# Eight value slabs of the memory tokens as one block ahead of the conv slabs, in a one-layer hybrid decoder on eight cores

## Chip, cores and metric

The kernel runs on the 8 cores of one Trainium2 chip. All cores run the same program on their own rows. The metric is the device time of one execution in microseconds (us), taken on the slowest core.

## The reference, cut to what matters

One decoder layer: a token mixer (input projections, a layer norm on v, a chunked spatial gate, a short convolution, two gated branches, an output projection), then cross-attention into 256 memory tokens, then a squared-ReLU MLP and a final RMSNorm. The part of the program that the change moves computes the values of the memory tokens; around it stand the spatial gate and the convolution.

```python
def mem_kv(mem, g_mem, w_k, w_v):
    mn = rmsnorm(mem, g_mem)
    k = (mn @ w_k).reshape(n, N_MEM, X_HEADS, X_HEAD_DIM)
    v = (mn @ w_v).reshape(n, N_MEM, X_HEADS, X_HEAD_DIM)
    return k, v

def layer(...):
    u, v, bg, cg, xin, ga, gb = jnp.split(rmsnorm(x, g) @ w_in, IN_SPLITS, axis=-1)
    v = layernorm(v, ln_v_g, ln_v_b)
    y_a = chunk_spatial_gate(u, v, w_spatial, b_spatial)
    conv, conv_state = causal_dwconv(cg * xin, conv_prev, conv_w)
    y_b = bg * conv
    merged = sigmoid(ga) * (y_a @ w_branch_a) + sigmoid(gb) * (y_b @ w_branch_b)
    h = x + merged @ w_mix_out
    h = h + cross_attn(rmsnorm(h, norm_x_g), k_mem, v_mem, w_q, w_x_out)
    h = h + square(relu(rmsnorm(h, norm_mlp_g) @ w_up)) @ w_down
```

Each core has 1024 prompt tokens and 128 sample tokens, and the 256 memory tokens of its sequence. The memory values are an output too (`mv`): each core stores the 128 rows that are its own.

## The kernel before

**Slabs.** All weights come as slabs of 128 partitions x 4096 elements, f32 in HBM and bf16 in SBUF, so a slab is 1024 KB when landed. They go into the tile `wbuf`, which has three slots (NB = 3), filled in rotation. `slab_order` lists the slabs in the order of their use, each with the PE unit that reads it last. GpSimd (POOL in the rows) issues each load at L574 as soon as that last unit of the slot's previous slab is done: a slab is never requested more than three slabs ahead.

**Orders written out by hand.** `pe_order`, `act_order` and `dve_order` give the units of TensorE (PE), ScalarE (ACT) and VectorE (DVE) as lists. Each engine works its list strictly in order, and counts its units in one semaphore (`pe_unit`, `act_op`, `dve_op`); a wait is always for a named unit of another list. SyncE (SP) issues the stores to HBM, also in a fixed order.

**Stages around the change.** First the value stage: units x and v compute the v projection of the tokens (L626, L637) into `vraw` (in the tile M). ACT normalises its nine token tiles in units vn (L1039), and DVE applies gain and bias in units lg, lf, lb (L1214, L1217, L1224, L1228), which write Y (in the tile BIG). Beside this the sum of squares of the memory tokens is made (units ms, mb), ending in the ACT copy mbc (L1079).

Then the conv stage, in the order of the list `CXBU`: slab cx c has units C and I (two of 48 matmuls of 384 columns, L605), slab bu c has units B, Z and U. Z (L671) applies the spatial gate's matrix to Y and needs lb of all nine tiles before its first run: `if c == 0: e.wait_ge(dve_op, DVE["lb", 8])`.

**The memory values.** Slab V s (weights `w_v`) holds 256 of the 2048 value columns. Unit V(s, mt) (L720) multiplies one half mt of the memory tokens, mnT (in the tile Z), with it: 16 matmuls of 256 columns into the PSUM bank `mb[mt]`. ACT then runs three operations for each slab: Vb(s, 0) scales bank 0 into the tile `Vb` (L1088), Vo(s) scales bank 0 into the staging tile `kst` (L1094), Vb(s, 1) scales bank 1. SP stores `kst` to `mv` (L526), 128 KB. There is one `kst`, and so

```python
elif kind == "Vo":
    s = u[1]
    if s:
        e.wait_ge(kst_out, 16 * s)
```

makes Vo(s) wait until the store of slab s - 1 has landed. In the kernel before, the table `V_AFTER` puts V 0 after the units of cx1 and the others each after one bu slab. The banks `mb` are shared with Z: V(s) waits for the DVE reads z01 and z2 of the Z before it, and Z(c) waits for Vb(c, 1).

After the conv stage follow the gate stage (slabs GA, GB, K, AB), the output projection, the attention by heads, and the MLP.

Of the kernel before, what the change touches and what calls it, by code (L numbers as in the profile page):

```python
# [32 lines left out]
PRODS = (2, 5, 1, 4, 3, 7, 6)  # L33


V_AFTER = {"cx1": 0, "bu0": 1, "bu1": 2, "bu2": 3, "bu3": 4, "bu4": 5, "bu5": 6, "bu6": 7}

CXBU = ["cx0", "cx1"] + [n for c in range(6) for n in ("bu%d" % c, "cx%d" % (c + 2))] + ["bu6", "bu7"]


def pe_order():

    o = [("x", k) for k in range(KC)]
    for s in range(3):
        for ti in range(9):
            if s or ti >= 7:
                o.append(("v", s, ti))
            if (s, ti) == (1, 3):
                o += [("rb", 0, 0), ("rb", 0, 1)]
            if (s, ti) == (1, 5):  # L50
                o.append(("rb", 0, 2))
            if s == 2 and ti < 4:
                o.append(("ms", ti))
            if (s, ti) == (2, 7):
                o.append(("mb",))
    for n in CXBU:
        c = int(n[2])
        o += [("C", c), ("I", c)] if n[:2] == "cx" else [("B", c), ("Z", c), ("U", c)]
        if n in V_AFTER:
            o += [("V", V_AFTER[n], 0), ("V", V_AFTER[n], 1)]  # L60
    for jj in range(8):
        j = 2 * jj
        o += [("GA", j), ("GA", j + 1), ("GB", j), ("GB", j + 1), ("K", j), ("K", j + 1)]
# [55 lines left out]
def act_order():  # L119

    o = [("sq", 0, k) for k in range(KC)] + [("rs", 0)]
    for s in range(3):
        for ti in range(9):
# [6 lines left out]
                o.append(("msq", {(1, 5): 0, (1, 7): 1, (2, 1): 2, (2, 3): 3}[s, ti]))  # L130
            if (s, ti) == (2, 4):
                o.append(("mrs",))
    o += [("mbc",), ("lnsq",)] + [("vn", ti) for ti in range(9)]
    for c in range(8):
        o += [(n, c) for n in ("cs", "t0", "t0s", "pl", "pss")]
        if c:
            o += [("Vb", c - 1, 0), ("Vo", c - 1), ("Vb", c - 1, 1)]
    o += [("Vb", 7, 0), ("Vo", 7), ("Vb", 7, 1)]
    for jj in range(8):
        j = 2 * jj  # L140
        o += [("sg", j, 0), ("sg", j + 1, 0), ("sg", j, 1), ("sg", j + 1, 1)]
# [22 lines left out]
def dve_order():  # L164
# [6 lines left out]
    def tiles(*ts):  # L171
        return [(n, t) for t in ts for n in (("lg", "lb") if t < 8 else ("lg", "lf", "lb"))]
# [4 lines left out]
    for n in CXBU:  # L177
        c = int(n[2])
        if n[:2] == "cx":
            a, b = cx(c)  # L180
            if c == 0:
                o += tiles(0, 1) + a + tiles(2, 3) + b + tiles(4)
            elif c == 1:
                o += a + tiles(5, 6) + b + tiles(7, 8)
            else:
                o += a + b
        else:
            o += [(m, c) for m in ("yb", "z01", "z2", "zr", "zs", "zrs", "ya")]
    for jj in range(8):
# [49 lines left out]
def slab_order():  # L239


    o = [(("v", s), "w_vx", s, ("v", max(s - 1, 0), 8)) for s in range(4)]
    for n in CXBU:
        c = int(n[2])
        if n[:2] == "cx":
            o.append((("cx", c), "w_cx", c, ("I", c)))
        else:
            o.append((("bu", c), "w_bu", c, ("U", c)))
        if n in V_AFTER:
            s = V_AFTER[n]  # L250
            o.append((("V", s), "w_v", s, ("V", s, 1)))
    for jj in range(8):
        o += [(("GA", jj), "w_ga", jj, ("GA", 2 * jj + 1)), (("GB", jj), "w_gb", jj, ("GB", 2 * jj + 1)),
              (("K", jj), "w_k", jj, ("K", 2 * jj + 1)), (("AB", jj), "w_ab", jj, ("BB", 2 * jj + 1))]
    o += [(("mix", s), "w_mix", s, ("mix", 2 * s + 1)) for s in range(8)]
    o += [(("q", 0, i), "w_q", i, ("q", 0, 2 * i + 1)) for i in range(2)]
    for h in range(1, 4):
        o += [(("q", h, i), "w_q", 2 * h + i, ("q", h, 2 * i + 1)) for i in range(2)]
        o += [(("xo", h - 1, i), "w_xo", 2 * (h - 1) + i, ("xo", h - 1, 8 * i + 7)) for i in range(2)]
    o += [(("xo", 3, i), "w_xo", 6 + i, ("xs", 1)) for i in range(2)]  # L260
    for fg in range(4):
        o += [(("up", fg, i), "w_up", 8 * fg + i, ("up", fg, 2 * i + 1)) for i in range(8)]
        o += [(("down", fg, i), "w_down", 8 * fg + i, ("dm", fg, i, 6)) for i in range(8)]
    return o
# [37 lines left out]
def build_program():  # L302
# [69 lines left out]
    with es:  # L372
# [134 lines left out]
        def _(e):  # L507
# [11 lines left out]
                e.dma_start(out=dst, in_=src).then_inc(const_in, 16)  # L519
            e.dma_start(out=lng.unsqueeze(1), in_=lnv[0:1, :].partition_broadcast(P)).then_inc(lnv_in, 16)  # L520
            e.dma_start(out=lnb.unsqueeze(1), in_=lnv[1:2, :].partition_broadcast(P)).then_inc(lnv_in, 16)
            e.wait_ge(dve_op, DVE["lf", 8])
            e.dma_start(out=chunkv_o[:, :], in_=vraw[:, 8, :]).then_inc(chunkv_out, 16)
            for s in range(8):
                e.wait_ge(act_op, ACT["Vo", s])
                e.dma_start(out=mv_o[:, s * 256:(s + 1) * 256], in_=kst).then_inc(kst_out, 16)  # L526
            e.wait_ge(act_op, ACT["pss", 7])
            e.dma_start(out=convp_o[:, :, :], in_=pl[:, :, :]).then_inc(conv_out, 16)
            e.dma_start(out=convs_o[:, :, :, :], in_=pss).then_inc(conv_out, 16)
# [53 lines left out]
        def _(e):  # L583
# [32 lines left out]
            for u in pe_order():  # L616
# [36 lines left out]
                elif kind in ("C", "I"):  # L653
                    a = take_set(u)
# [9 lines left out]
                elif kind == "Z":  # L664

                    c = u[1]
                    if c == 0:
                        e.wait_ge(dve_op, DVE["lb", 8])
                    e.wait_ge(act_op, ACT["Vb", c, 1])
                    for ti in range(8):  # L670
                        m = e.matmul(mb[ti // 4][:, (ti % 4) * P:(ti % 4 + 1) * P], lhsT=Y[:, c, ti * P:(ti + 1) * P],  # L671
                                     rhs=WsT[:, 0, c // 2, :], start=True, stop=True)
# [38 lines left out]
                elif kind == "V":  # L711
                    s, mt = u[1], u[2]
                    wb = slab(("V", s))
                    if s:
                        e.wait_ge(dve_op, DVE["z01" if mt == 0 else "z2", s - 1])
                    else:
                        e.wait_ge(act_op, ACT["mbc",])
                        e.wait_ge(dve_op, DVE["mn", 3])
# [937 lines left out]
```

## Time and profile before

| | us |
|---|---|
| median of three runs | 2285.48 |
| fastest, slowest of them | 2284.09, 2584.56 |
| the profiled execution, its own time | 2284.13 |
| its span, core 3 (the slowest of 8; the fastest has 2268.2) | 2281.9 |
| PE busy | 2173.5 |
| DVE busy | 956.0 |
| ACT busy | 329.6 |
| POOL busy | 148.9 |

All rows below are of core 3. Times are counted from the first instruction of the span. A matmul's busy time holds its way through the array, so neighbouring ones overlap; the pace is read from start to start. In a timeline row the first number is the start, the second the length of the whole run of equal instructions, and the brackets at its end hold the idle time before it and who ended it. "POOLq" and "SPq" are the DMA queues of GpSimd and SyncE. Line numbers are those of the kernel before; the same lines stand at numbers lower by five to eight in the changed one.

### The profile page before, as it was taken

How to read it: one execution, taken by the hardware profiler on the slowest of the kernel's cores; microseconds unless marked ns; L12 is line 12 of the kernel's file. 1: busy time of each engine (PE TensorE's matmuls, PEld its weight loads, DVE VectorE, ACT ScalarE, POOL GpSimd, SP SyncE). 2: the span in 40 equal slices, each digit the busy share in tenths (PEclk: the TensorE clock that was granted, in tenths of full speed). 3: DMA queues.
4: the chain of work that ended last, by engine and by line, in shares of the span. 5: the costliest groups of instructions: out<-in, count | busy, mean ns of one | idle time of the engine just before them, and what ended most of it. 6: DMA issues, size and time to landing. Idle time of an engine off the chain costs nothing.

```text
span 2281.9 us, 37147 instructions; the slowest of 8 cores (2268.2 to 2281.9 us)
## 1 busy us (share of the span) xinstructions
PE 2173.5 (95%) x15758; PEld 1419.4 (62%) x15758; DVE 956.0 (42%) x1061; ACT 329.6 (14%) x488; POOL 148.9 (7%) x284
## 2 busy tenths in 40 slices
PE   4999999999999999989999899999999999999994
PEld 2656666666666666556565566776677667766783
DVE  1273433222222221125336423762277227732676
ACT  2620110101110122111112411001100110011110
POOL 0000000000000000112221000000000000000000
PEclk8999999999999999999999999999999999999997
DMA  8645555454454595589999343443344433434444
GB/s 202 145 86 95 91 102 92 86 92 80 81 91 77 92 227 117 90 130 159 150 152 152 52 75 71 69 84 58 72 75 75 74 64 69 83 65 75 75 75 166
DMA packets 51280, 226.17 MB, mean 99 GB/s; under 512 B 6192, under 2 KB 8624, under 8 KB 32304
## 3 DMA queue, kind: packets, MB, share of 16 engines
q0 software_dynamic: 40320, 189.06, 49.0%
q1 hardware_dynamic: 10800, 34.75, 4.6%
q8 instruction: 128, 2.10, 0.4%
q14 instruction: 32, 0.26, 0.0%
HBM read 400.63 MB, written 12.20 MB: 181 GB/s over the span
## 4 chain that ended last, share of the span: by engine, by line
PE 87%; DMA 6%; DVE 3%; issue 2%; ACT 1%; POOL 0%; DVEq 0%; SPq 0%; ACTq 0%; POOLq 0%
PE PS L605 60%; PE PS L950 18%; DMA Z<-xT 2%; PE PS L637 2%; DMA wbuf<-w_mix 1%; DMA UW<-cv 1%; PE PS L720 1%; PE PS L708 1%; PE PS L869 1%; DMA rbc<-ck 1%; DVE BIG L1533 1%; PE PS L758 1%; PE PS L781 1%; DMA rbc<-cv 1%; PE PS L626 1%
## 5 line engine op out<-in xcount | busy, mean ns | idle before, releaser
L605 PE MATMUL PS<-BIG,wbuf 128*128 128x384 bf16 (+1 forms) x3840 | 635.4, 327 | 1.2 <-ACT UW L1079 1.2
L605 PE MATMUL PS<-Z,wbuf 128*128 128x384 bf16 x3648 | 602.5, 328 | 0.0
L605 PEld LDWEIGHTS PS<-BIG,wbuf 128*128 128x128 bf16 x3840 | 375.7, 98 | 253.7 <-issue 3.2
L605 PEld LDWEIGHTS PS<-Z,wbuf 128*128 128x128 bf16 x3648 | 356.8, 98 | 236.5 <-issue 5.8
L950 PE MATMUL PS<-M,wbuf 128*128 128x288 bf16 x2048 | 261.3, 286 | 7.9 <-DVE BIG L1513 7.5
L950 PEld LDWEIGHTS PS<-M,wbuf 128*128 128x128 bf16 x2048 | 200.0, 98 | 59.9 <-issue 9.3
L605 PE MATMUL PS<-M,wbuf 128*128 128x384 bf16 x1344 | 228.5, 326 | 4.9 <-DVE BIG L1381 1.9
L1462 DVE SCALAR_TENSOR_TENSOR UW<-PS,rbc 128x1152 f32<-128x1152 f32 x64 | 86.9, 1357 | 323.0 <-PE PS L605 314.0
L950 PE MATMUL PS<-UW,wbuf 128*128 128x288 bf16 x1536 | 199.8, 286 | 0.0
L1128 ACT ACTIVATE M<-UW 128x1152 bf16<-128x1152 f32 x64 | 74.4, 1163 | 755.2 <-DVE UW L1462 755.2
L605 PEld LDWEIGHTS PS<-M,wbuf 128*128 128x128 bf16 x1344 | 127.3, 97 | 86.1 <-issue 6.8
L950 PEld LDWEIGHTS PS<-UW,wbuf 128*128 128x128 bf16 x1536 | 149.7, 98 | 37.5
L1381 DVE TENSOR_TENSOR BIG<-PS,BIG 128x1152 f32<-128x1152 f32 x64 | 86.6, 1357 | 142.8 <-PE PS L605 141.6
L1340 DVE TENSOR_TENSOR Z<-PS,rbc 128x1152 f32<-128x1152 f32 x32 | 43.4, 1358 | 197.8 <-PE PS L605 197.8
L1517 DVE TENSOR_TENSOR BIG<-PS,BIG 128x1152 f32<-128x1152 f32 x64 | 86.9, 1358 | 53.0 <-PE PS L950 52.6
L1513 DVE TENSOR_TENSOR BIG<-BIG,PS 128x1152 f32<-128x1152 f32 x64 | 86.7, 1354 | 13.9 <-PE PS L950 9.9
L1521 DVE TENSOR_TENSOR BIG<-PS,BIG 128x576 f32<-128x576 f32 x96 | 72.8, 758 | 33.4 <-PE PS L950 27.4
L1084 ACT ACTIVATE Z<-Z 128x1152 f32<-128x1152 f32 x32 | 37.2, 1163 | 340.7 <-DVE Z L1340 340.6
L1348 DVE TENSOR_TENSOR Z<-PS,Z 128x1152 f32<-128x1152 f32 x32 | 43.4, 1358 | 76.1 <-PE PS L605 76.1
L626 PE MATMUL PS<-wbuf,BIG 128*128 128x512 bf16 x112 | 35.0, 465 | 30.0 <-DVE BIG L1155 16.2
L1395 DVE CAST M<-PS 128x1152 bf16<-128x1152 f32 x12 | 16.3, 1358 | 94.9 <-PE PS L605 94.9
L990 ACT ACTIVATE UW<-BIG 128x1152 bf16<-128x1152 f32 (+1 forms) x32 | 35.5, 1110 | 121.5 <-DVE BIG L1381 112.2
(185 smaller groups left out, 1325.9 us busy)
## 6 DMA issues: line engine op xcount, KB each, us to landing
wbuf<-w_up POOLq DMA_DIRECT2D x32, 1024.0 KB, 8.5
wbuf<-w_down POOLq DMA_DIRECT2D x32, 1024.0 KB, 9.1
UW<-ck POOLq DMA_DIRECT2D x45, 256.0 KB, 10.1
UW<-cv POOLq DMA_DIRECT2D x45, 256.0 KB, 9.3
Z<-xT SPq DMA_DIRECT2D x16, 577.0 KB, 10.2
BIG<-xT SPq DMA_DIRECT2D x16, 576.0 KB, 34.7
y<-BIG SPq DMA_DIRECT2D x16, 576.0 KB, 4.9
wbuf<-w_cx POOLq DMA_DIRECT2D x8, 1024.0 KB, 9.5
```

The lines of the kernel that those rows point to most:

```text
L605: m = e.matmul(a[:, t, 0:w], lhsT=wb[:, k0 + k, col:col + P], rhs=src[:, k0 + k, t * NW:t * NW + w], start=(k == 0), stop=(k == nk - 1))
L626: e.matmul(vb_of(0, ti), lhsT=X[:, k, ti * P:(ti + 1) * P], rhs=wb[:, k, :], start=(k == 0), stop=(k == KC - 1))
L637: m = e.matmul(vb_of(s, ti)[:, 0:n], lhsT=X[:, k, ti * P:(ti + 1) * P], rhs=wb[:, k, :], start=(k == 0), stop=(k == KC - 1))
L950: mm = e.matmul(out[:, hf, :], lhsT=wt[:, c, :], rhs=rhs[c][:, hf * TQ:(hf + 1) * TQ], start=(first and c == 0), stop=(c == 7), skip_group ...
L1128: e.activation(out=H[:, h_of(j), :], in_=tu, func=AF.Square).then_inc(act_op, 1)
L1340: e.tensor_tensor(out=t3(G[:, q, :]), in0=acc_of(src)[:, :, 0:NW], in1=t3(rbc[:, 0:TO]), op=ALU.mult).then_inc(dve_op, 1)
L1348: e.tensor_tensor(out=t3(G[:, q, :]), in0=acc_of(src)[:, :, 0:NW], in1=t3(G[:, q, :]), op=ALU.mult).then_inc(dve_op, 1)
L1381: e.tensor_tensor(out=t3(R[:, k, :]), in0=acc_of(src)[:, :, 0:NW], in1=t3(R[:, k, :]), op=ALU.add).then_inc(dve_op, 1)
L1462: e.scalar_tensor_tensor(out=t3(tu), in0=acc_of(("up", fg, j))[:, :, 0:NW], scalar=0.0, in1=t3(rbc[:, 0:TO]), op0=ALU.max, op1=ALU.mult).t ...
L1513: e.tensor_tensor(out=diag, in0=diag, in1=twice(pair["b" if i == 2 else "c"]), op=ALU.subtract).then_inc(dve_op, 1)
L1517: e.tensor_tensor(out=o, in0=twice(pair["b" if i == 4 else "c"]), in1=o, op=ALU.add).then_inc(dve_op, 1)
L1521: e.tensor_tensor(out=o, in0=pair["d" if i == 6 else "a"], in1=o, op=ALU.add).then_inc(dve_op, 1)
```

## The change

All eight V slabs are used in one block between the value stage and the conv stage. The lists of PE, ACT, DVE and the slabs are rewritten for it: ACT spreads the nine vn over the first four V slabs, DVE does all nine tiles before its first conv work, and SP's eight stores of `kst` come ahead of the store of `chunkv`. V(s, 0) now waits for Vo(s - 1) and V(s, 1) for Vb(s - 1, 1); Z(c) waits for z2(c - 1). No instruction is added or removed.

```diff
-V_AFTER = {"cx1": 0, "bu0": 1, "bu1": 2, "bu2": 3, "bu3": 4, "bu4": 5, "bu5": 6, "bu6": 7}
...
+    o += [("V", s, mt) for s in range(8) for mt in range(2)]
     for n in CXBU:
         c = int(n[2])
         o += [("C", c), ("I", c)] if n[:2] == "cx" else [("B", c), ("Z", c), ("U", c)]
-        if n in V_AFTER:
-            o += [("V", V_AFTER[n], 0), ("V", V_AFTER[n], 1)]
...
-    o += [("mbc",), ("lnsq",)] + [("vn", ti) for ti in range(9)]
+    o += [("mbc",), ("lnsq",)]
+    for s in range(8):
+        o += [("vn", ti) for ti in ((0, 1, 2), (3, 4), (5, 6), (7, 8))[s]] if s < 4 else []
+        o += [("Vb", s, 0), ("Vo", s), ("Vb", s, 1)]
     for c in range(8):
         o += [(n, c) for n in ("cs", "t0", "t0s", "pl", "pss")]
-        if c:
-            o += [("Vb", c - 1, 0), ("Vo", c - 1), ("Vb", c - 1, 1)]
-    o += [("Vb", 7, 0), ("Vo", 7), ("Vb", 7, 1)]
...
             if c == 0:
-                o += tiles(0, 1) + a + tiles(2, 3) + b + tiles(4)
-            elif c == 1:
-                o += a + tiles(5, 6) + b + tiles(7, 8)
-            else:
-                o += a + b
+                o += tiles(*range(9))
+            o += a + b
...
     o = [(("v", s), "w_vx", s, ("v", max(s - 1, 0), 8)) for s in range(4)]
+    o += [(("V", s), "w_v", s, ("V", s, 1)) for s in range(8)]
...
-        if n in V_AFTER:
-            s = V_AFTER[n]
-            o.append((("V", s), "w_v", s, ("V", s, 1)))
...
-            e.wait_ge(dve_op, DVE["lf", 8])
-            e.dma_start(out=chunkv_o[:, :], in_=vraw[:, 8, :]).then_inc(chunkv_out, 16)
             for s in range(8):
                 e.wait_ge(act_op, ACT["Vo", s])
                 e.dma_start(out=mv_o[:, s * 256:(s + 1) * 256], in_=kst).then_inc(kst_out, 16)
+            e.wait_ge(dve_op, DVE["lf", 8])
+            e.dma_start(out=chunkv_o[:, :], in_=vraw[:, 8, :]).then_inc(chunkv_out, 16)
...
-                    e.wait_ge(act_op, ACT["Vb", c, 1])
+                    if c:
+                        e.wait_ge(dve_op, DVE["z2", c - 1])
+                    else:
+                        e.wait_ge(act_op, ACT["Vb", 7, 1])
...
-                        e.wait_ge(dve_op, DVE["z01" if mt == 0 else "z2", s - 1])
+                        e.wait_ge(act_op, ACT["Vo", s - 1] if mt == 0 else ACT["Vb", s - 1, 1])
```

TensorE, from the end of cx1 to V 1 in the kernel before (L720 are the V units, L605 the conv units and L671 is Z):

```order
L605 MATMUL PS<-BIG,wbuf 128x386
L720 MATMUL PS<-wbuf,Z 128x256 x32
L605 MATMUL PS<-BIG,wbuf 128x384 x48
L671 MATMUL PS<-UW,BIG 128x128 x8
L661 MATMUL PS<-UW,BIG 128x128
L605 MATMUL PS<-BIG,wbuf 128x384 x48
L720 MATMUL PS<-wbuf,Z 128x256 x32
```

TensorE, from the last tiles of the value stage to the first conv unit in the changed kernel (L629 is the value stage, L693 the unit mb, L715 the V units, L597 the conv units):

```order
L629 MATMUL PS<-wbuf,BIG 128x256 x64
L693 MATMUL PS<-UW,ones_f 128x256
L629 MATMUL PS<-wbuf,BIG 128x256 x16
L715 MATMUL PS<-wbuf,Z 128x256 x256
L597 MATMUL PS<-BIG,wbuf 128x384 x2
L597 MATMUL PS<-BIG,wbuf 128x386
```

The 256 matmuls of the eight V slabs, which stood in pieces of 32, now stand in one row ahead of the first conv unit.

ScalarE, from mbc to the second Vo in the kernel before (L1079 is mbc, L1039 are the vn, L1049 to L1064 the conv stage's copies, L1088 is Vb and L1094 Vo):

```order
L1079 COPY UW<-PS 128x256 [waits pe_unit]
L1032 ACTIVATE st<-st 128x9 [waits dve_op]
L1039 ACTIVATE M<-M,st 128x1024 [waits act_op,dve_op]
L1039 ACTIVATE M<-M,st 128x1024 x8
L1049 COPY Z<-UW 128x16x2 [waits const_in,dve_op]
L1054 ACTIVATE Z<-Z,cw 128x1024 [waits dve_op]
L1059 ACTIVATE Z<-Z,cw 128x128 [waits act_op]
```

ScalarE, at the same place in the changed kernel (L1074 is mbc, L1034 are the vn, L1083 is Vb and L1089 Vo):

```order
L1074 COPY UW<-PS 128x256 [waits pe_unit]
L1027 ACTIVATE st<-st 128x9 [waits dve_op]
L1034 ACTIVATE M<-M,st 128x1024 [waits act_op,dve_op]
L1034 ACTIVATE M<-M,st 128x1024 x2
L1083 ACTIVATE UW<-PS,st 128x256 [waits pe_unit]
L1089 ACTIVATE Z<-PS,st 128x256
L1083 ACTIVATE UW<-PS,st 128x256 [waits pe_unit]
L1034 ACTIVATE M<-M,st 128x1024 x2
L1083 ACTIVATE UW<-PS,st 128x256 [waits pe_unit]
L1089 ACTIVATE Z<-PS,st 128x256 [waits kst_out]
```

Three vn stand ahead of the first Vb and Vo now, and each later Vo, with its wait for the store before it (`kst_out`), follows three ACT operations or five behind the one before, where formerly a whole pair of conv slabs lay between two of them.

GpSimd's loads of slabs in the kernel before, from the last value slab on:

```order
L574 DMA wbuf<-w_vx 128x4096
L574 DMA wbuf<-w_cx 128x4096 [waits pe_unit] x2
L574 DMA wbuf<-w_v 128x4096 [waits pe_unit]
L574 DMA wbuf<-w_bu 128x4096 [waits pe_unit]
L574 DMA wbuf<-w_v 128x4096 [waits pe_unit]
L574 DMA wbuf<-w_cx 128x4096 [waits pe_unit]
```

And in the changed kernel:

```order
L566 DMA wbuf<-w_vx 128x4096
L566 DMA wbuf<-w_v 128x4096 [waits pe_unit] x8
L566 DMA wbuf<-w_cx 128x4096 [waits pe_unit] x2
L566 DMA wbuf<-w_bu 128x4096 [waits pe_unit]
L566 DMA wbuf<-w_cx 128x4096 [waits pe_unit]
```

The eight loads of `w_v` now follow one another, with no load of a conv slab among them.

## Rows read from the trace of the kernel before

**Rows 1.** The page: the span, and its first part for PE, DVE, ACT, POOL

```profile
span 2281.9 us, 37147 instructions; the slowest of 8 cores (2268.2 to 2281.9 us)
...
PE 2173.5 (95%) x15758; PEld 1419.4 (62%) x15758; DVE 956.0 (42%) x1061; ACT 329.6 (14%) x488; POOL 148.9 (7%) x284
```

**Rows 2.** Busy time by stretch: us, PE, PEld, DVE, ACT, POOL, PEclk, DMA share, GB/s

```profile
150.00:160.00 10.00, 7.78 (x48) 4.41 (x45) 8.99 (x9) 1.94 (x8) 0.53 (x1) 1.00 1.00 171
160.00:170.00 10.00, 8.76 (x50) 5.07 (x51) 4.57 (x6) 0.00 (x0) 0.00 (x0) 0.83 0.31 93
...
300.00:350.00 50.00, 50.00 (x331) 31.44 (x330) 21.65 (x29) 5.61 (x16) 1.69 (x4) 1.00 0.51 90
```

**Rows 3.** Timeline of PE around the end of the value stage and the first Z

```profile
103.84 0.34 PE L691 MATMUL PS<-ones_b,UW 128*128 128x1 bf16 x8 [2.03 <-ACT UW L1072]
...
114.61 31.79 PE L605 MATMUL PS<-BIG,wbuf 128*128 128x384 bf16 x192 [1.19 <-ACT UW L1079]
146.24 3.65 PE L720 MATMUL PS<-wbuf,Z 128*128 128x256 bf16 x32
149.73 8.05 PE L605 MATMUL PS<-BIG,wbuf 128*128 128x384 bf16 x48
161.24 0.68 PE L671 MATMUL PS<-UW,BIG 128*128 128x128 bf16 x8 [3.47 <-DVE BIG L1228]
...
161.83 9.62 PE L605 MATMUL PS<-BIG,wbuf 128*128 128x384 bf16 x48
```

**Rows 4.** Timeline of DVE: the first and the last operation on the nine tiles

```profile
118.75 1.22 DVE L1214 TENSOR_TENSOR M<-M,Z 128x1024 f32<-128x1024 f32 x1 [1.44 <-ACT M L1039]
...
160.29 0.69 DVE L1228 CAST BIG<-M 128x1024 bf16<-128x1024 f32 x1
```

**Rows 5.** Timeline of ACT: mbc, the nine vn, and two of the Vo

```profile
114.25 0.37 ACT L1079 COPY UW<-PS 128x256 f32<-128x256 f32 x1
...
117.41 10.30 ACT L1039 ACTIVATE M<-M,st 128x1024 f32<-128x1024 f32 x9 [0.97 <-DVE st L1207]
...
194.57 0.46 ACT L1094 ACTIVATE Z<-PS,st 128x256 f32<-128x256 f32 x1
...
387.15 0.47 ACT L1094 ACTIVATE Z<-PS,st 128x256 f32<-128x256 f32 x1
```

**Rows 6.** Timeline of POOL: issues of slab loads

```profile
113.96 0.53 POOL L574 DMA_DIRECT2D wbuf<-w_v  x1 [18.95 <-PE PS L637]
...
146.94 0.53 POOL L574 DMA_DIRECT2D wbuf<-w_v  x1 [15.29 <-PE PS L605]
150.43 0.53 POOL L574 DMA_DIRECT2D wbuf<-w_cx  x1 [2.97 <-PE PS L720]
...
191.30 0.53 POOL L574 DMA_DIRECT2D wbuf<-w_cx  x1 [15.29 <-PE PS L605]
...
385.48 0.53 POOL L574 DMA_DIRECT2D wbuf<-w_ga  x1 [15.75 <-PE PS L605]
388.97 0.53 POOL L574 DMA_DIRECT2D wbuf<-w_gb  x1 [2.97 <-PE PS L720]
```

**Rows 7.** Issues 113:115, 146.5:147.5, 150:151, then stores 194:196, 387.5:388 (count, KB, us to landing)

```profile
wbuf<-w_v POOLq DMA_DIRECT2D x1, 1024.0 KB, 8.7
...
wbuf<-w_v POOLq DMA_DIRECT2D x1, 1024.0 KB, 10.9
...
wbuf<-w_cx POOLq DMA_DIRECT2D x1, 1024.0 KB, 12.3
...
mv<-Z SPq DMA_DIRECT2D x1, 128.0 KB, 6.0
...
mv<-Z SPq DMA_DIRECT2D x1, 128.0 KB, 12.6
```

**Rows 8.** The page's third part: the queue of the slab loads

```profile
q0 software_dynamic: 40320, 189.06, 49.0%
```

**Rows 9.** Timeline of PE in the first stage, after a long idle time

```profile
58.11 3.15 PE L626 MATMUL PS<-wbuf,BIG 128*128 128x512 bf16 x7 [5.93 <-DVE BIG L1155]
```

## The prediction

> **What bounds the kernel now.** I read the page first: PE is busy for 2173.5 of 2281.9 us, DVE for 956.0, ACT and POOL far less [rows 1]. So a change of order costs or gains only what it does to PE's idle time and to its clock. Next I cut the span into stretches. From the second conv slab pair on PE is busy 50.00 of 50 us at a granted clock of 1.00, and the DMA engines are at 0.51 [rows 2]: nothing waits there, and slabs are asked for well ahead. Then I read PE's timeline at the two seams of the stage [rows 3]. There the reader should see three things. The conv stage starts at 114.61, after 1.19 us of idle time that ended with the copy mbc. A V slab takes 149.73 - 146.24 = 3.49 us of PE, 1.75 for each of its two units. And the first Z stands still for 3.47 us, until DVE has cast the last tile; the 48 matmuls after it take 9.62 us where 48 equal ones had taken 8.05, and the granted clock of that stretch is 0.83 against 1.00 [rows 2]. The low level of 1.2 GHz after the stall costs 1.57 us on top.
>
> **What the change takes away.** DVE's tile work runs from 118.75 to 160.98 now, because conv work lies between the tiles [rows 4]. In the block it has only tiles to do: 9 tiles at about 2.4 us, with the cast and the extra addition about 24 us, so it ends near 143 if ACT keeps ahead. ACT does: nine vn take 10.30 us [rows 5]. As the first Z now comes after the block and after C0, I0, C1, I1 and B0, its wait ends long before. Both the stall and its low clock go: -3.47 - 1.57 = -5.0 us. What is late next there is nothing: the first conv units follow work that is done.
>
> The waits of V on z01 and z2 and of Z on Vb cost nothing before (PE has no gap in the stretch at 300 to 350) and cost nothing now. The 28 us of V matmuls are only moved. In the conv stage that is left, C, I, B and U follow each other without V between them. A slab there still keeps PE for some 16 us and is asked for more than 30 us ahead, so it arrives in time. DVE had 21.65 us of work in 50 there [rows 2]; without the V slabs that is the same work in about 45, still half idle. I put both at nothing. SP's store of chunkv, now behind the eight stores of kst, is waited for only in the gate stage, over 200 us later: nothing.
>
> **What the change adds: a block that consumes slabs faster than they come.** Before, a V slab of 3.49 us lay between slabs of 16 us. In the block one follows the other, and three things feed it.
>
> First, its start. V(0, 0) waits for mbc, the same copy of 114.25 to 114.62 that ended the wait of C0 [rows 3, 5], so it starts at about 114.6 and V 0 is done at 118.1. The slab of V 1 was loaded in the value stage, but V(1, 0) waits for Vo 0, and this stands behind three vn on ACT. A vn takes 10.30 / 9 = 1.14 us, the first starts at 117.41: they end at 120.8, Vb and Vo follow, Vo 0 ends near 121.7. PE idles for 3.6 us.
>
> Second, the store. Vo(s) waits for the landing of the store of Vo(s - 1), and V(s + 1, 0) waits for Vo(s). Such a store took 6.0 us when one slab was in flight (Vo at 194.57, a slab issued at 191.30) and 12.6 us when two were (Vo at 387.15, slabs issued at 385.48 and 388.97) [rows 5 to 7]. A round is then Vo 0.46 + wake and issue about 0.3 + store 6.0 + wake 0.2 = about 7.0 us, with PE working for 3.5 of them. I take the 6.0, and say below what 12.6 would do.
>
> Third, the slabs. A lone slab lands 8.7 us after its issue [rows 7]. The queue of the slabs was busy for 49.0% of 2281.9 us with 189.06 MB [rows 8]; a slab has 1.049 MB, so it takes 1118 x 1.049 / 189.06 = 6.2 us of all 16 engines, and 2.5 are delay. Two that overlap: issued at 146.94 and 150.43, the second landed 12.3 us after its issue [rows 6, 7], at about 163.3 with the issue's own 0.5; from 150.0 (first issue, 0.5, 2.5) that is 13.3 us for two, 6.6 each. So slabs cannot come faster than one in 6.2 to 6.6 us, almost the round of the store. Slot by slot, the load for V(s + 3) starts 0.7 us after V(s) (rows 3 and 6 give 149.73 and 150.43) and may take 12.3 + 0.5: V 5's end is what frees the slot of cx0.
>
> Now the sum, with rounds of 7.0 us. Vo 0 ends at 121.7, Vo 6 at 121.7 + 6 x 7.0 = 163.7; V 7 runs from 163.8 to 167.3. V 5 runs from 149.8 to 153.3, so the load of cx0 is issued at 154.0 and lands by 166.8. C0 starts at 167.3. Without any wait it would start at 114.6 + 8 x 3.49 = 142.5. Stalls: 24.8 us. The idle time ahead of V 7 is about 3.5 us, like the one that lowered the clock before the first Z (after 2.03 us at 103.84 no loss was seen), and I add one such loss at the end of the block, 1.6 us. The losses inside the block are hidden: V(s, 0) may take 3.5 instead of 1.75 us and still be done before the store lands.
>
> Sum: +24.8 + 1.6 - 5.0 = +21.4 us on the profiled execution's own 2284.13, which makes 2305.5. That execution is 1.35 us (0.06%) below the median of the runs, 2285.48; I forecast 2306.
>
> **The unknown costs from both sides.** No row shows slabs back to back, nor a store among them. If the store is never the last (it lands in 3 us), the bound is the slot: 0.7 + 0.5 + 8.7 + 3.5 = 13.4 us for three slabs, 4.5 each, if the engines could give it, which their 6.2 forbids. 4.5 would give -15 and a total of +6. 6.2 gives -5, so +16.6. If each store takes the 12.6 us seen beside two slabs, a round is 13.6 us and C0 comes 6 x 6.6 = 40 us later: +61. But long rounds leave the engines idle, a slab in 6.2 of 13.6 us, and then a store is again beside one slab or none. So the ends lie apart, and I take the value near the lower one.
>
> **A rule weighed.** At 161.24 a gap of 3.47 us was followed by 9.62 us in place of 8.05, and at 58.11, after 5.93 us, seven matmuls of 512 columns took 3.15 us, the pace of 1.2 GHz [rows 3, 9]. The Trainium skill, "TensorE: Matmul & The Clock Gate", section "HAM oscillation — how this bites in real kernels", describes kernels whose compute per weight tile is shorter than the wait for the next one, so that every tile starts at the low clock. By that rule this block would run at 1.2 GHz throughout; by the rows alone only its longer gaps cost. What this would do here is rival 3, worked out from rows.
>
> **Rivals.**
> 1. *Slabs and stores overlap better.* Rounds of 5.5 us: for it speaks that the DMA engines were only at 0.51 and that a 6.0 us store may owe its time to the slab beside it; against it the 6.2 us of engine time. -9 us: 2297.
> 2. *Stores queue behind two slabs.* Loads are issued about once a round, and each takes longer than a round, so two are in flight often. Rounds of 9 us: +12, 2318. With all at 13.6 us: 2345. This is the way to more than 2%: that needs rounds above 7.0 + (2331 - 2306) / 6 = 11.2 us. Against it: it slows itself, as said.
> 3. *The low clock holds through the block.* A slab then takes 7.0 us of PE, V 1 to V 7 run without a gap from 121.8 to 170.8, C0 starts 3.5 us later and its first matmuls are slow as already counted: about +25, 2309 to 2312. Against it: gaps vanish, and with them the cause.
> 4. *Cover holds* (the other side: not slower). The -5.0 at the first Z is real; if slabs and stores come as fast as PE needs them, only the 3.6 us ahead of V 1 is paid: 2282.7. It decides from rounds under 3.5 + (5.0 - 3.6) / 6 = 3.7 us. Nothing in rows 7 and 8 lets a slab come so often; only that loads of the value stage may have got ahead speaks for it, and the trace has only two slots ahead.
>
> **How the numbers follow.** Forecast (rounds of 6.6 to 7.6 us) 0.52; rival 1 0.18; rival 2 0.17, of which 0.04 beyond 2%; rival 3 0.08; rival 4 0.05. About 2% is also what a measurement of this kernel can tell from no change: 45.7 us, so slower by that is 0.04, faster by it 0.01 for what I have not seen, within it 0.95. The likeliest case alone spans 2302 to 2312. The range must reach into rivals 1 and 2: 2293 (rounds of about 4.8) to 2328 (rounds of about 10.7).
>
> **What would show it right or wrong.** In the changed kernel's profile: no wait of the first Z, and a granted clock of 1.00 there. The first conv matmul near 167 instead of 114.61. PE busy about half of 118 to 167, V slabs starting every 7 us or so, with the waits ended by ACT's Vo (itself released by the store) or by a slab's landing, and DMA share near 0.9. After C0 no gap until the gate stage, which begins 21 us later than before. If V slabs start every 5 us, or the conv stage has gaps of its own, the forecast is wrong; if the block's waits all end with slabs and stores land in 3 us, the number may hold but the second term was not the pacer.

## The result, and the profile after

The changed kernel takes 2310.72 us (median of four runs, 2306.81 to 2311.67) where the kernel before takes 2284.67 (median of three, 2284.09 to 2285.48): a ratio of 1.0111, with a 95% interval of 1.0094 to 1.0129. That is +26.0 us, slower, but by less than 2%. The forecast was 2306. Some runs fall into a slower state, in which the cores of one die or of both show a lower clock (2584.56 us for one of the kernel before), and no time below is taken from such a run.

The rows below are of core 4, the slowest one now. Its block begins at 110.32, not at 114.61 as on core 3 before; the cores differ by some microseconds in the first stage, so lengths are compared and not moments. The page's head and its first part, as in [rows 1]:

```profile
span 2308.8 us, 37128 instructions; the slowest of 8 cores (2294.9 to 2308.8 us)
...
PE 2178.8 (94%) x15739; PEld 1422.3 (62%) x15758; DVE 956.0 (41%) x1061; ACT 330.6 (14%) x488; POOL 148.9 (6%) x284
```

PE is busy for 5.3 us more, though no matmul was added (some now run at the low clock, as the next rows show); the rest of the 26.9 us between the two spans is idle time. Where it lies, the timeline of PE shows (L715 are the V units, L597 the conv units, L666 is Z), as in [rows 3]:

```profile
110.32 3.65 PE L715 MATMUL PS<-wbuf,Z 128*128 128x256 bf16 x32 [1.45 <-DVE st L1173]
117.22 6.53 PE L715 MATMUL PS<-wbuf,Z 128*128 128x256 bf16 x32 [3.25 <-ACT Z L1089]
126.31 5.32 PE L715 MATMUL PS<-wbuf,Z 128*128 128x256 bf16 x32 [2.56 <-ACT Z L1089]
134.84 3.65 PE L715 MATMUL PS<-wbuf,Z 128*128 128x256 bf16 x32 [3.21 <-ACT Z L1089]
141.63 3.65 PE L715 MATMUL PS<-wbuf,Z 128*128 128x256 bf16 x32 [3.14 <-ACT Z L1089]
150.13 5.32 PE L715 MATMUL PS<-wbuf,Z 128*128 128x256 bf16 x32 [4.86 <-ACT Z L1089]
157.21 3.65 PE L715 MATMUL PS<-wbuf,Z 128*128 128x256 bf16 x32 [1.75 <-ACT Z L1089]
170.08 5.72 PE L715 MATMUL PS<-wbuf,Z 128*128 128x256 bf16 x32 [9.22 <-ACT Z L1089]
175.63 39.68 PE L597 MATMUL PS<-BIG,wbuf 128*128 128x384 bf16 x240
215.15 0.61 PE L666 MATMUL PS<-UW,BIG 128*128 128x128 bf16 x8
```

The reader is to see that each V slab is preceded by idle time, and from V 1 on each of these seven waits ends with ACT's L1089, which is Vo; none ends with the landing of a slab. In the last two rows the conv units and Z follow without any bracket: the 3.47 us of [rows 3] are gone. The columns of [rows 2], for a stretch inside the block and for one in the conv stage:

```profile
118.00:167.00 49.00, 27.35 (x190) 20.97 (x187) 18.60 (x16) 13.13 (x22) 3.17 (x6) 0.85 0.86 149
...
215.00:225.00 10.00, 10.00 (x68) 6.16 (x67) 5.27 (x8) 0.00 (x0) 0.53 (x1) 1.00 0.09 19
```

What held Vo shows in ACT's timeline, as in [rows 5]:

```profile
116.62 0.46 ACT L1089 ACTIVATE Z<-PS,st 128x256 f32<-128x256 f32 x1
...
125.69 0.47 ACT L1089 ACTIVATE Z<-PS,st 128x256 f32<-128x256 f32 x1 [4.33 <-DMA mv<-Z]
...
149.52 0.47 ACT L1089 ACTIVATE Z<-PS,st 128x256 f32<-128x256 f32 x1 [5.41 <-DMA mv<-Z]
...
169.46 0.47 ACT L1089 ACTIVATE Z<-PS,st 128x256 f32<-128x256 f32 x1 [9.78 <-DMA mv<-Z]
```

On this core Vo 1 to Vo 6 all wait for the store to `mv` (on core 2, Vo 2 and Vo 3 find their store already landed). The chain that ended last is in the same place a pure relay: store 8.46, 7.89, 6.16, 7.88, 6.45 and 12.24 us, with one Vo of 0.5 us between each two. From Vo 0 to Vo 6 it takes 169.46 - 116.62 = 52.8 us, 8.8 a round on this core; on the eight cores 7.9 to 9.1, in the mean 8.3. The slabs came in time. Three issues of slab loads, then the time to landing of the last two of them and of the longest store (rows as in [rows 6, 7]):

```profile
145.82 0.53 POOL L566 DMA_DIRECT2D wbuf<-w_v  x1 [6.26 <-PE PS L715]
156.00 0.53 POOL L566 DMA_DIRECT2D wbuf<-w_cx  x1 [9.64 <-PE PS L715]
161.40 0.53 POOL L566 DMA_DIRECT2D wbuf<-w_cx  x1 [4.88 <-PE PS L715]
```

```profile
wbuf<-w_cx POOLq DMA_DIRECT2D x1, 1024.0 KB, 10.5
wbuf<-w_cx POOLq DMA_DIRECT2D x1, 1024.0 KB, 11.2
...
mv<-Z SPq DMA_DIRECT2D x1, 128.0 KB, 12.2
```

The store was issued at 157.1 beside the load of 156.00, and the load of 161.40 joined them: one store beside two slabs, as at 387.15 of [rows 5, 6]. The first seven stores of all eight cores say the same. With about one slab load in flight over their time (0.8 to 1.2 on the average) 24 of them took 5.4 us in the mean, with 1.2 to 1.6 in flight 24 took 8.9, and with more five took 11.0.

DVE's last tile work stands at 141.41 (in [rows 4] it was at 160.29), 34 us ahead of the first conv unit:

```profile
141.41 0.69 DVE L1223 CAST BIG<-M 128x1024 bf16<-128x1024 f32 x1
```

One table of all cores, worked out from their timelines, carries the rest. "Block" is the time from the first V matmul to the first conv matmul; "K" is the start of the first K unit in the gate stage, and "end" the span. All are means of the eight cores of one profiled execution, in us.

| kernel | block | K | end |
|---|---|---|---|
| before | none | 434.3 | 2275.6 |
| changed | 61.1 | 461.8 | 2301.5 |
| eight staging tiles | 51.3 | 452.7 | 2296.0 |
| the same, one store | 48.0 | 448.8 | 2290.6 |
| small slabs | 37.9 | 440.0 | 2279.6 |
| small slabs, eight staging tiles | 36.5 | 437.9 | 2279.8 |
| V units doubled | 57.6 | 458.3 | 2300.5 |
| vn behind Vb and Vo | 59.7 | 460.2 | 2302.6 |
| block of two slabs | 8.6 | 429.9 | 2270.8 |
| two slabs early | none | 427.9 | 2267.6 |

K comes 27.5 us later than before and the end 25.9; the time is lost ahead of K, in the block.

### The profile page after: what moved, and what is told of

Read it like the earlier page. It is cut to its first block, busy times and chain, and to the rows that moved or that the text cites. A ratio compares the mean times of both kernels' runs of the same rounds, so it can differ in the third digit from the quotient of the medians.

```text
span 2308.8 us, 37128 instructions; the slowest of 8 cores (2294.9 to 2308.8 us)
## 1 busy us (share of the span) xinstructions
PE 2178.8 (94%) x15739; PEld 1422.3 (62%) x15758; DVE 956.0 (41%) x1061; ACT 330.6 (14%) x488; POOL 148.9 (6%) x284
## 4 chain that ended last, share of the span: by engine, by line
PE 88%; DMA 6%; DVE 3%; issue 2%; ACT 2%; POOL 0%; DVEq 0%; ACTq 0%; SPq 0%; POOLq 0%
PE PS L597 61%; PE PS L945 18%; DMA mv<-Z 2%; DMA Z<-xT 2%; PE PS L629 2%; DMA UW<-cv 1%; PE PS L703 1%; PE PS L864 1%; DMA rbc<-ck 1%; DVE BIG L1528 1%; PE PS L753 1%; PE PS L776 1%; PE PS L618 1%; PE PS L715 0%; PE PS L838 0%
## 5 line engine op out<-in xcount | busy, mean ns | idle before, releaser
L597 PE MATMUL PS<-BIG,wbuf 128*128 128x384 bf16 (+1 forms) x3840 | 632.5, 326 | 0.0
L597 PE MATMUL PS<-Z,wbuf 128*128 128x384 bf16 x3648 | 603.4, 328 | 0.0
L597 PEld LDWEIGHTS PS<-BIG,wbuf 128*128 128x128 bf16 x3840 | 375.1, 98 | 252.2
L597 PEld LDWEIGHTS PS<-Z,wbuf 128*128 128x128 bf16 x3648 | 357.3, 98 | 237.1 <-issue 6.6
L597 PE MATMUL PS<-M,wbuf 128*128 128x384 bf16 x1344 | 228.5, 326 | 4.1 <-DVE BIG L1376 1.9
L597 PEld LDWEIGHTS PS<-M,wbuf 128*128 128x128 bf16 x1344 | 127.3, 97 | 85.3 <-issue 5.9
L1508 DVE TENSOR_TENSOR BIG<-BIG,PS 128x1152 f32<-128x1152 f32 x64 | 86.7, 1354 | 14.1 <-PE PS L945 10.3
L1079 ACT ACTIVATE Z<-Z 128x1152 f32<-128x1152 f32 x32 | 37.2, 1163 | 340.7 <-DVE Z L1335 340.7
L715 PE MATMUL PS<-wbuf,Z 128*128 128x256 bf16 x256 | 37.5, 318 | 29.4 <-ACT Z L1089 28.0
L618 PE MATMUL PS<-wbuf,BIG 128*128 128x512 bf16 x107 | 34.1, 470 | 26.0 <-DMA wbuf<-w_vx 12.1
```

What stands on the lines that cost most here:

```text
L597: m = e.matmul(a[:, t, 0:w], lhsT=wb[:, k0 + k, col:col + P], rhs=src[:, k0 + k, t * NW:t * NW + w], start=(k == 0), stop=(k == nk - 1))
L618: e.matmul(vb_of(0, ti), lhsT=X[:, k, ti * P:(ti + 1) * P], rhs=wb[:, k, :], start=(k == 0), stop=(k == KC - 1))
L1508: e.tensor_tensor(out=diag, in0=diag, in1=twice(pair["b" if i == 2 else "c"]), op=ALU.subtract).then_inc(dve_op, 1)
```

## The experiments

**Eight staging tiles.** Vo(s) writes a tile of its own, in room that the conv stage uses only later.

```diff
+        kq = [Zr[:, 6438 + 256 * i:6694 + 256 * i] for i in range(8)]
...
-                e.dma_start(out=mv_o[:, s * 256:(s + 1) * 256], in_=kst).then_inc(kst_out, 16)
+                e.dma_start(out=mv_o[:, s * 256:(s + 1) * 256], in_=kq[s]).then_inc(kst_out, 16)
...
-                    if s:
-                        e.wait_ge(kst_out, 16 * s)
-                    e.activation(out=kst, in_=mb[0][:, 0:256], func=AF.Copy,
+                    e.activation(out=kq[s], in_=mb[0][:, 0:256], func=AF.Copy,
...
+                    if c < 2:
+                        e.wait_ge(kst_out, 16 * 8)
```

> The changed kernel with eight staging tiles for the stores of the memory values in place of one, so that Vo(s) waits for no store. Theory A (each round of the block is paced by the landing of the one staging tile's store, which is slowed by the slabs in flight): the wait of Vo on the stores is gone, the next bound is a slab in 6.2 to 6.6 us; from the start of V 0 to the first conv unit it takes about 50 us instead of 60 to 65, and the time falls by 8 to 13 us, to 2298 to 2303. Theory B (the landing of the slabs is the pacer and the store only ends at the same moment): PE now waits for the slabs at the same places, block of 60 us or more, time within 3 us of 2310.

The block fell from 61.1 to 51.3 us, as theory A said. The timeline of PE on core 0 shows what ends the waits now:

```profile
129.85 3.65 PE L716 MATMUL PS<-wbuf,Z 128*128 128x256 bf16 x32 [2.63 <-DMA wbuf<-w_v]
136.97 3.65 PE L716 MATMUL PS<-wbuf,Z 128*128 128x256 bf16 x32 [3.46 <-DMA wbuf<-w_v]
144.03 5.32 PE L716 MATMUL PS<-wbuf,Z 128*128 128x256 bf16 x32 [3.41 <-DMA wbuf<-w_v]
151.71 5.32 PE L716 MATMUL PS<-wbuf,Z 128*128 128x256 bf16 x32 [2.36 <-DMA wbuf<-w_v]
158.59 3.65 PE L716 MATMUL PS<-wbuf,Z 128*128 128x256 bf16 x32 [1.56 <-DMA wbuf<-w_v]
165.18 25.04 PE L598 MATMUL PS<-BIG,wbuf 128*128 128x384 bf16 x141 [2.93 <-DMA wbuf<-w_cx]
```

The slabs themselves, (165.18 - 129.85) / 5 = 7.1 us each on this core. So the slabs' landing is the second bound, close behind the first. The stores are not faster for it. The first six of each core now take 12.9 us in the median, against 7.7 in the changed kernel, but nothing in the block waits for them any more. The timed runs show the gain less clearly: 2304.2, 2304.3 and 2321.1 us, a ratio of 1.0123 with an interval of 1.0072 to 1.0175, which holds that of the changed kernel. The experiment with one store, below, gives a firmer time.

**Small slabs.** The loads of V 2 to V 7 bring 256 of 4096 columns, so the memory values of these slabs are made from other numbers.

```diff
+                    n = 256 if name[0] == "V" and name[1] >= 2 else SLAB
-                    e.dma_start(out=wbuf[:, slab_slot[i], :], in_=W[w][row, :, :]).then_inc(w_in[slab_slot[i]], 16)
+                    e.dma_start(out=wbuf[:, slab_slot[i], 0:n], in_=W[w][row, :, 0:n]).then_inc(w_in[slab_slot[i]], 16)
```

> The changed kernel with one staging tile, but the loads of the slabs V 2 to V 7 bring only 256 of their 4096 columns (their memory values are then made from other numbers; all instructions of the engines stay). Theory A: a store takes its 6 to 12 us only because of the slab packets beside it; alone it lands in about 3 us, a round is about 4 us, the block about 36 to 40 us, the time near 2286 to 2290. Rival C (a store's 6 to 8 us are its own): rounds stay at 7 us or more, block near 58 us, time above 2303.

The stores on core 0, times to landing, and PE's timeline there:

```profile
DMA to landing us min/median/max: 1.9/1.9/11.7
```

```profile
115.40 3.65 PE L716 MATMUL PS<-wbuf,Z 128*128 128x256 bf16 x32 [1.45 <-DVE st L1174]
122.30 7.15 PE L716 MATMUL PS<-wbuf,Z 128*128 128x256 bf16 x64 [3.25 <-ACT Z L1090]
129.66 17.74 PE L716 MATMUL PS<-wbuf,Z 128*128 128x256 bf16 x160 [0.21 <-ACT Z L1090]
149.99 39.67 PE L598 MATMUL PS<-BIG,wbuf 128*128 128x384 bf16 x240 [2.59 <-DMA wbuf<-w_cx]
```

A store of the same 128 KB through the same single tile lands in 1.9 us where no full slab is in flight, and then five V slabs run in one piece. The store of 11.7 us is the one issued beside the full conv slabs. The block is 37.9 us, the time of the one run 2292.0 (expected 2286 to 2290). On its slowest core, core 6, one store still met two full conv slabs, took 13.3 us and held V 7 back for 10.3 us. Rival C is out: a store's 6 to 12 us are the slabs' packets beside it.

**V units doubled.** Each V unit's 16 matmuls are made twice into the same bank, with the same result.

```diff
-                    for k in range(KC):
+                    for k in list(range(KC)) * 2:
                         m = e.matmul(mb[mt][:, 0:256], lhsT=mnT[:, k, mt * P:(mt + 1) * P], rhs=wb[:, k, :],
```

> The changed kernel with each V unit's 16 matmuls made twice, into the same bank (28 us more of PE work, same result). Theory A: PE's work hides under stores and slabs except in the last V slab and partly in the first two, +4 to +9 us on the changed kernel: 2314 to 2320. Rival D (PE at its low clock is what the block waits for): the whole added work shows, +28 us or more: 2338 and above.

Both missed, and A came nearer: 2310.8 us in one run, nothing added, and the block even 3.5 us shorter, 57.6. On six cores it runs without a gap after its start, on the other two with two gaps of 1.8 to 3.1 us. PE and POOL on core 4:

```profile
114.67 56.05 PE L715 MATMUL PS<-wbuf,Z 128*128 128x256 bf16 x512 [1.45 <-DVE st L1173]
170.56 19.76 PE L597 MATMUL PS<-BIG,wbuf 128*128 128x384 bf16 x119
```

```profile
122.36 0.53 POOL L566 DMA_DIRECT2D wbuf<-w_v  x1 [8.06 <-PE PS L715]
129.34 0.53 POOL L566 DMA_DIRECT2D wbuf<-w_v  x1 [6.46 <-PE PS L715]
136.33 0.53 POOL L566 DMA_DIRECT2D wbuf<-w_v  x1 [6.46 <-PE PS L715]
143.32 0.53 POOL L566 DMA_DIRECT2D wbuf<-w_v  x1 [6.46 <-PE PS L715]
```

Two things follow. More PE work inside the block costs it nothing on balance: 56 us of matmuls at a clock of 1.00 fit where 28 us had been with a clock of 0.85. And evenly spaced loads go with shorter stores: the loads go out every 6.99 us and the stores land in 6.3 us in the median, with none above 7.7 on this core. In the changed kernel the loads come in bunches, 3.5 to 16 us apart on the eight cores. On core 2, for one, they went out at 137.02, 140.51 and 144.37, and the Vo that was issued among them and the next one lie 14 us apart. That the spacing is the cause was not tried by itself; the rows of both kernels only agree with it.

**One store.** The eight staging tiles, and a single store of 1024 KB behind Vo 7.

```diff
-            for s in range(8):
-                e.wait_ge(act_op, ACT["Vo", s])
-                e.dma_start(out=mv_o[:, s * 256:(s + 1) * 256], in_=kst).then_inc(kst_out, 16)
+            e.wait_ge(act_op, ACT["Vo", 7])
+            e.dma_start(out=mv_o[:, :], in_=Zr[:, 6438:8486]).then_inc(kst_out, 16)
```

> The changed kernel with eight staging tiles and one store of 1024 KB after the last V slab in place of eight of 128 KB. The eight staging tiles alone left rounds of 7.1 us that all ended with a slab's landing, where the queue's busy share gives 6.2 us a slab. If the eight small stores take that difference from the slabs, rounds fall to 6.2 to 6.6 us and V 0 to C 0 takes 45 to 49 us instead of 51. If they don't (overlapping slabs and the loads of the other core of the pair take it), rounds stay at 7 us and V 0 to C 0 at 50 to 52.

The block is 48.0 us and the time 2302.1, a ratio of 1.0073 (1.0055 to 1.0092). On core 0:

```profile
125.46 3.65 PE L715 MATMUL PS<-wbuf,Z 128*128 128x256 bf16 x32 [1.50 <-DMA wbuf<-w_v]
...
157.43 12.84 PE L597 MATMUL PS<-BIG,wbuf 128*128 128x384 bf16 x77 [2.66 <-DMA wbuf<-w_cx]
```

(157.43 - 125.46) / 5 = 6.4 us a slab, near the 6.2 of [rows 8]. The small stores thus took about 0.7 us from each slab (7.1 less 6.4; the two means of the block, 51.3 and 48.0, say the same for five slabs). This is the shortest block found with full slabs: with no small store in its way the kernel is still 17.6 us slower than the one before (2284.5 beside it).

**Small slabs and eight staging tiles**, the edits of the first two together:

> The changed kernel with both paces taken away: eight staging tiles, and loads of 256 columns for the slabs V 2 to V 7 (their memory values are made from other numbers). If stores and slabs are the whole of the block's waits, what is left is 8 x 3.49 us of PE work and the 3.25 us ahead of V 1: V 0 to C 0 in 31 to 34 us, and no low clock behind V 2. If a bank's reader on ACT (Vb, Vo behind the vn) is a third pace, it shows as gaps ahead of V 2 to V 4 and the block takes 36 us or more.

36.5 us, above the 31 to 34 expected. On core 0, with 34.1, nearly all is accounted for by the 3.25 us ahead of V 1, the PE work, and 2.20 us for the first conv slab, which is a full one and is issued as late as V 5 ends:

```profile
120.69 17.63 PE L717 MATMUL PS<-wbuf,Z 128*128 128x256 bf16 x160 [0.21 <-ACT Z L1091]
140.52 29.64 PE L599 MATMUL PS<-BIG,wbuf 128*128 128x384 bf16 x179 [2.20 <-DMA wbuf<-w_cx]
```

I had forgotten this slab, for which the other cores wait 2.5 to 4.8 us. There is no third pace in the block; on all eight cores the gap of 0.2 us ahead of V 2 is all that the banks' readers leave. Some cores add low clock behind the first gap.

**vn behind Vb and Vo.** ACT's order within each step turned round, so that the first Vo needn't wait for three vn.

```diff
-        o += [("vn", ti) for ti in ((0, 1, 2), (3, 4), (5, 6), (7, 8))[s]] if s < 4 else []
         o += [("Vb", s, 0), ("Vo", s), ("Vb", s, 1)]
+        o += [("vn", ti) for ti in ((0, 1, 2), (3, 4), (5, 6), (7, 8))[s]] if s < 4 else []
```

> The changed kernel with ACT's Vb and Vo of each slab ahead of the vn of its step, in place of behind them. The first Vo then ends near 2.9 us after V 0's start instead of 6.8, V 1 starts without a gap, and as each later Vo hangs on the store of the one before, the whole chain moves forward: V 0 to C 0 shorter by 3 to 4 us, 57 instead of 61 in the mean of the cores. Rival (the slabs are the real pacer and the store only shadows them): no change, 61.

Neither: 59.7 us, about a third of the gain, and 2312.9 in one run. The gap ahead of V 1 is gone, but a longer one follows it (PE, then Vo 1 on ACT, core 7):

```profile
114.41 7.15 PE L715 MATMUL PS<-wbuf,Z 128*128 128x256 bf16 x64 [1.45 <-DVE st L1173]
130.49 6.36 PE L715 MATMUL PS<-wbuf,Z 128*128 128x256 bf16 x32 [8.94 <-ACT Z L1089]
```

```profile
129.88 0.47 ACT L1089 ACTIVATE Z<-PS,st 128x256 f32<-128x256 f32 x1 [7.50 <-DMA mv<-Z]
```

Vo 0 at 116.78 let its store go out earlier, but on this core Vo 1 could only start at 129.88: the loads of V 2 to V 4 left at 113.50, 118.60 and 122.10, and the store came in among them. A store issued earlier beside the same loads didn't land earlier by as much: a round is 8.7 us here, on the average of the cores, against 8.3 in the changed kernel. The rival had a part of the truth: what is taken from one wait goes to another.

**Block of two slabs.** Built on the kernel before: V 0 and V 1 stand between value stage and conv stage, V 2 to V 7 between the conv slabs.

```diff
-V_AFTER = {"cx1": 0, "bu0": 1, "bu1": 2, "bu2": 3, "bu3": 4, "bu4": 5, "bu5": 6, "bu6": 7}
+V_AFTER = {"bu1": 2, "bu2": 3, "bu3": 4, "bu4": 5, "bu5": 6, "bu6": 7}
...
+    o += [("V", s, mt) for s in range(2) for mt in range(2)]
...
-    o += [("mbc",), ("lnsq",)] + [("vn", ti) for ti in range(9)]
+    o += [("mbc",), ("lnsq",), ("Vb", 0, 0), ("Vo", 0), ("Vb", 0, 1)] + [("vn", ti) for ti in range(9)]
+    o += [("Vb", 1, 0), ("Vo", 1), ("Vb", 1, 1)]
```

> The kernel before with V 0 and V 1 as a block of two between value stage and conv stage, their slabs having been loaded during the value stage, and V 2 to V 7 behind bu1 to bu6 as before; Vb and Vo of V 0 stand ahead of the vn. If a block costs only what its slabs and stores are late, a block of two costs nothing, and the first Z loses its wait and its low clock: 2278 to 2280, the same as with the two slabs between the conv slabs. Rival (V next to the value stage is itself dear, by the banks or by ACT): 2285 or more.

2279.3 us, a ratio of 0.9979 (0.9970 to 0.9989). The first Z no longer waits, on any core. The V slabs take their bare 7.0 us, and on four cores the first conv slab is late by 1.3 to 3.6 us, on the others by 0.5 at most (core 0):

```profile
112.71 7.15 PE L724 MATMUL PS<-wbuf,Z 128*128 128x256 bf16 x64 [1.45 <-DVE st L1182]
122.40 39.67 PE L607 MATMUL PS<-BIG,wbuf 128*128 128x384 bf16 x240 [2.55 <-DMA wbuf<-w_cx]
```

V next to the value stage isn't dear in itself: the block is 8.6 us in the mean, 1.6 more than its work. Already the third slab in a row, here the conv slab, comes late; blocks of three to seven V slabs were not tried.

**Two slabs early.** Also on the kernel before: V 0 behind cx0, V 1 behind cx1, and two of DVE's tiles moved forward.

```diff
-V_AFTER = {"cx1": 0, "bu0": 1, "bu1": 2, "bu2": 3, "bu3": 4, "bu4": 5, "bu5": 6, "bu6": 7}
+V_AFTER = {"cx0": 0, "cx1": 1, "bu1": 2, "bu2": 3, "bu3": 4, "bu4": 5, "bu5": 6, "bu6": 7}
...
-                o += tiles(0, 1) + a + tiles(2, 3) + b + tiles(4)
+                o += tiles(0, 1) + a + tiles(2, 3) + b + tiles(4, 5)
...
-                o += a + tiles(5, 6) + b + tiles(7, 8)
+                o += tiles(6) + a + tiles(7, 8) + b
```

> The kernel before with V 0 moved to behind cx0 and V 1 to behind cx1, both ahead of the first Z (V 2 to V 7 stay behind bu1 to bu6), and DVE's tiles moved a little forward. If the 3.47 us stall of the first Z and the low clock behind it cost what the rows say, 5.0 us, and no slab comes late because none of the three slots is asked to turn faster than once in 16 us: 2280, a ratio of 0.998. Rival: the wait moves to another unit (B 0 for its slab, or V 1 for its bank) and the time stays at 2285.

2276.9 us, a ratio of 0.9967 (0.9952 to 0.9981): the fastest of all, 8 us below the kernel before (2284.8 beside it). PE from the conv stage's start (core 6) has one gap, at its head, and the first Z follows B 0 at once:

```profile
113.55 15.97 PE L606 MATMUL PS<-BIG,wbuf 128*128 128x384 bf16 x96 [1.19 <-ACT UW L1082]
129.36 3.66 PE L723 MATMUL PS<-wbuf,Z 128*128 128x256 bf16 x32
132.85 15.98 PE L606 MATMUL PS<-BIG,wbuf 128*128 128x384 bf16 x96
148.66 3.65 PE L723 MATMUL PS<-wbuf,Z 128*128 128x256 bf16 x32
152.16 8.05 PE L606 MATMUL PS<-BIG,wbuf 128*128 128x384 bf16 x48
160.04 0.61 PE L672 MATMUL PS<-UW,BIG 128*128 128x128 bf16 x8
```

DVE's last tile on the same core:

```profile
151.39 0.69 DVE L1231 CAST BIG<-M 128x1024 bf16<-128x1024 f32 x1
```

This is the changed kernel's gain without its block. But the run doesn't show that the V slab filled the stall, because its second edit would have been enough. The last cast ends 152.08 - 113.55 = 38.5 us after the first conv matmul, where in the kernel before it ended 46.4 us after it and held up a Z that was ready at 43.2 ([rows 3, 4]). With DVE's tiles moved forward alone, the first Z would, by these rows, have found its data without a further V slab ahead of it. That was not run.

K came 6.4 us earlier in the mean; 1.0 of that lay ahead of the conv stage already (it began at 111.7 in the mean, 112.8 in the kernel before), so the stall and its clock were worth 5.4.

## Why the prediction was right, and which term was off

**The stall of the first Z.** Forecast -5.0. From the first conv matmul to K, without the 27.9 us of V work, the kernel before takes 293.6 us in the mean of the cores and the changed one 288.2: -5.4. The last experiment gives the same. Right in size. One step in it was not: ACT didn't keep ahead, because vn 5 to vn 8 stood behind Vo units that waited for stores. DVE's last cast ended 31.8 us after the block's start on core 4, not 28.4, which cost nothing, as the first Z came much later.

**No cost in the conv stage.** Right: no bracket in PE's timeline from C 0 on, and a clock of 1.00.

**The block's start.** V 0 began after 1.45 us where C 0 had waited 1.19, and V 1 after 3.25 (forecast 3.6). Right, but for what ended the first of these waits: a DVE operation (L1173, done at 110.12 on core 4), 0.05 us behind mbc. That V 1's wait is worth its length was believed too, and the turned ACT order showed that it isn't: of 3.3 us given back at the front, 1.4 were left at the end.

**The round.** This is the term that was mis-sized. "I take the 6.0" for the store; in the block the first six stores of each core took 7.5 us in the mean (8.2 on core 4), and a round was 8.3 us on the average of the cores, not 7.0. Over six rounds that is 6 x 1.28 = 7.7 us. The block was forecast at 52.7 us and 1.6 for the clock at its end, 54.3, and measured 61.1: the round is the whole of the difference of 6.8, less 0.3 at the block's start and 0.6 for the clock at its end. The mechanism, that the single staging tile's store paces the block because slabs fly beside it, was right: with the tile multiplied the waits move to the slabs, with the slabs made small the store lands in 1.9 us. Rival 2 had the better size: stores beside two slabs, 12.2 us at the worst on core 4, rounds of 9 us. It was priced at 2318; the truth lies between it and the forecast, since one slab beside the store and two alternate. By the prediction's own sum a round of 8.28 us makes 2306 + 7.7 = 2313.7, above the 2302 to 2312 that it gave its likeliest case; 2310.7 lies inside only because of small terms that it didn't foresee, which is luck.

**The slabs.** Forecast one in 6.2 to 6.6 us; found 7.1 with the eight small stores beside them and 6.4 without. Right to within half a microsecond, and right that they stand close behind the store: taking away the whole wait on stores gave back 10 us of the block, not the 33 that separate it from its work.

**The low clock.** Forecast as one loss of 1.6 us at the end, and those inside the block as hidden. V 7 took 5.72 us on core 4 where 3.65 is the full pace: 2.1. In the mean of the cores it was 1.0, as on four of them V 7 ran at full pace. Inside the block, 5.32 and 6.53 instead of 3.65 stand in several rows. The doubled V units, 7 us for each slab, added nothing to the time, so such lengths had room under the round, though their even spacing of the loads makes that no clean proof. The Trainium skill, "TensorE: Matmul & The Clock Gate", section "HAM oscillation — how this bites in real kernels", lets one expect every tile after such a wait at the low clock. Here it was only some of them: on core 4 the gap of 3.21 us before V 3 was followed by full pace, that of 3.25 before V 1 by 6.53 us. And shorter waits were not always free. After 2.03 us of idle time [rows 3] show no loss, but at the same place in the changed kernel, after 2.02 or 2.03 us, 64 matmuls took 8.7 or 8.8 us instead of 7.15 on cores 0, 1 and 7. Rival 3, the low clock through the whole block, was priced at 2309 to 2312, which holds the measured time. Its mechanism did not occur: V 1 to V 7 did not run without a gap on any core, and most waits before them are longer than 1 us.

**The sum.** +21.4 us forecast, +27.5 found at K: 6.8 from the block, less 0.4 for the larger gain at Z, less 0.3 because the block began that much earlier in the mean. The spans are only 25.9 apart, so 1.6 us came back in later stages, which was in no step of mine. From K to the end the ten profiled kernels take 1839.6 to 1843.3 us in the mean of the cores (the kernel before 1841.3), though these stages are the same in all. So 1.6 us is no more than this part varies by, and its cause stays open.

## What to carry to other kernels

A buffer ring three deep hides loads only as long as the work on three slabs is longer than their transfer: here slabs of 16 us of work among those of 3.5 made every load free, and eight slabs of 3.5 us in a row could not follow each other faster than one in 6.4 us. Before small units are gathered into a block, divide the bytes by the queue's measured rate and compare with the work. A single staging tile for stores is harmless until its round is asked to be shorter than a store beside loads, which took four times as long as a store alone (7.5 us against 1.9). And a stall of 3.5 us on another engine's data asks for 3.5 us only: one slab moved, together with DVE's tiles a little earlier, took it away, and eight weren't needed. Look first whether the other engine's own order can be changed; here DVE's tiles alone would, by the rows, have been early enough.

## What was not expected

*Which core is the slowest.* The two cores of a pair (0 and 1, 2 and 3, and so on) differ by 8 to 12 us at the end, in both kernels, and much of that arises only in the attention stage. In the kernel before, core 0 reached the first query matmul of the samples at 933.6 us and core 1 at 937.5; at the first matmul of the last attention projection they were at 1229.7 and 1240.5, so 3.9 us had become 10.8. In the changed kernel core 1 came first, by 960.7 to 965.2, and it was core 0 that lost, 1266.3 to 1256.9. The core of a pair that comes second lost there in all four pairs of both kernels, 2 to 12 us against its partner. A change of a few microseconds early on can so choose another core as the slowest, which is why the means of eight cores are compared here. What in the stage does this wasn't tried, nor was the order of a pair changed by itself.

*More work in less time.* The block with twice the matmuls was 3.5 us shorter in the mean of one execution each, probably by the spacing that it gave to the loads.
